# Six of eight blocks of the first row tile's output projection beside attention units 4 to 14, in a hybrid decoder layer

### Which function is being tuned?

```
h   = rms(x) * (1 + sc1) + sh1
z   = h @ w_in                           # nine slices of 256 columns
out_a, out_b, out_c                      # recurrence, short convolution, state space
out_d = attention(q, k, v)               # three dilated patterns, merged by their log sums
mix = [out_a, out_b, out_c, out_d], each group normalised, * out_norm
x   = x + g1 * (mix @ w_out)             # the output projection
h2  = rms(x) * (1 + sc2) + sh2
x   = x + g2 * moe(h2)                   # 4 groups x 8 experts, top 2
```

### What does the change do?

The load of `mixl` for tile 0 is placed at slot 0 instead of slot 43. Parts 0 to 2 of both halves of tile 0's projection leave slots 50 to 52 and 54 to 56 and are placed at slots 4, 6, 8 (half 0) and 10, 12, 14 (half 1), in each behind the slot's transposes and ahead of its `ap`. Part 3 of each half stays, at slots 53 and 57. POOL no longer waits for the first attention block ahead of the load of `wo`.

```diff
         def sample(u):
-            out = [("qb",)] if u == 4 else [("ldq", 3)] if u == 28 else []
+            out = [("mx", 0)] if u == 0 else [("qb",)] if u == 4 else [("ldq", 3)] if u == 28 else []
+            if 4 <= u < 16 and u % 2 == 0:
+                out.append(("p", 0, *divmod(u // 2 - 2, 3)))
             return out + SAMPLE.get(u - FIRST_SAMPLE, [])
...
-            out = [("p", i, j // 4, j % 4)] + out
+            early = [("mx", 0), *(("p", 0, q, part) for q in range(2) for part in range(3))]
+            out = [s for s in [("p", i, j // 4, j % 4)] + out if s not in early]
...
                 pool.wait_ge(S("v_mm"), NT)
-                pool.wait_ge(S("att_o"), AT["att_o"] + 1)
                 pool.dma_start(wo, A["w_out"]).then_inc(S("ld_wo"), 16)
```

### Where does the old version spend its time?

The page is one execution under the profiler, slowest core; times in us unless marked ns, Lnnn a source line. Parts: engine busy times, 40 slices in busy tenths (PEclk is TensorE's granted clock), DMA queues, the critical chain, the costliest instruction groups (busy, mean ns, idle before and its releaser), DMA issues.

```text
span 2402.2 us, 27992 instructions
## 1 busy us (share of the span) xinstructions
PE 2166.7 (90%) x7615; PEld 1092.0 (45%) x7616; DVE 852.5 (35%) x1969; ACT 562.8 (23%) x1110; POOL 284.8 (12%) x463
## 2 busy tenths in 40 slices
PE   3996999999989899999599299999999999999995
PEld 1343555544545665656244144444444444444342
DVE  3566554014572455565365511111111111111112
ACT  3410010225532434443122111111111111111111
POOL 0001020100010000001222211111111111111111
PEclk8998999999999589999899599999999999999998
DMA  9253131431546522223754635774479788687873
GB/s 376 93 215 60 54 70 54 169 98 70 136 161 192 180 65 104 100 91 139 246 209 156 216 128 162 274 251 150 155 262 335 268 325 321 215 309 270 308 251 70
DMA packets 122756, 438.91 MB, mean 183 GB/s; under 512 B 31955, under 2 KB 70579, under 8 KB 102115
## 3 DMA queue, kind: packets, MB, share of 16 engines
q1 hardware_dynamic: 92520, 309.99, 35.2%
q0 software_dynamic: 26032, 112.64, 17.4%
q10 hardware_dynamic: 4112, 15.14, 1.6%
HBM read 356.39 MB, written 83.10 MB: 183 GB/s over the span
## 4 chain that ended last, share of the span: by engine, by line
PE 77%; DVE 9%; DMA 5%; issue 4%; ACT 2%; POOL 1%; SPq 1%; DVEq 0%; ACTq 0%; POOLq 0%
PE bank L2550 20%; PE bank L2191 12%; PE bank L2578 10%; PE bank L2455 7%; PE bank L2554 4%; PE bank L2299 3%; PE bank L2354 3%; PE bank L2331 2%; PE bank L2581 2%; PE bank L2516 2%; PE bank L2341 2%; PE bank L2303 1%; PE bank L2271 1%; DMA arena<-xT 1%; DMA arena<-kc 1%
## 5 line engine op out<-in xcount | busy, mean ns | idle before, releaser
L2550 PE MATMUL bank<-arena 128*128 128x512 f32 x1120 | 491.0, 595 | 14.7 <-issue 14.7
L2191 PE MATMUL bank<-arena 128*128 128x512 f32 (+1 forms) x960 | 359.0, 533 | 9.6 <-ACTq L1066 9.6
L2550 PEld LDWEIGHTS bank<-arena 128*128 128x128 f32 x1120 | 211.9, 190 | 289.8 <-issue 289.8
L2578 PE MATMUL bank<-arena 128*128 128x512 f32 x560 | 249.6, 598 | 11.4 <-issue 11.2
L2191 PEld LDWEIGHTS bank<-arena 128*128 128x128 f32 x960 | 168.4, 191 | 193.9 <-issue 193.0
L2455 PE MATMUL bank<-arena 128*128 128x512 f32 x512 | 243.1, 599 | 0.0
L2083 DVE COPY arena<-bank 128x512 f32<-128x512 f32 x50 | 34.6, 693 | 550.3 <-PE bank L2565 550.3
L2578 PEld LDWEIGHTS bank<-arena 128*128 128x128 f32 x560 | 103.0, 189 | 135.1 <-issue 125.9
L2093 DVE TENSOR_TENSOR arena<-bank,arena 128x512 f32<-128x512 f32 (+1 forms) x50 | 34.5, 691 | 255.6 <-PE bank L2578 210.7
L2455 PEld LDWEIGHTS bank<-arena 128*128 128x128 f32 x512 | 87.8, 191 | 75.9 <-issue 75.8
L985 POOL DMA_INDIRECT o_y<-arena x50 | 79.3, 1586 | 307.5 <-issue 171.0
(11 more groups left out here) (475 smaller groups left out, 2562.2 us busy)
## 6 DMA issues: line engine op xcount, KB each, us to landing
arena<-wg SPq DMA_DIRECT2D x32, 2048.0 KB, 9.4
arena<-wu SPq DMA_DIRECT2D x32, 2048.0 KB
arena<-wd SPq DMA_DIRECT2D x32, 2048.0 KB, 8.1
arena<-mod_w SPq DMA_DIRECT2D x12, 2048.0 KB, 17.8
z_d<-arena ACTq DMA_DIRECT2D x12, 1056.0 KB, 6.4
arena<-z_d POOLq DMA_DIRECT2D x10, 1056.0 KB, 7.7
arena<-kc POOLq DMA_DIRECT2D x8, 1280.0 KB, 10.0
arena<-vc POOLq DMA_DIRECT2D x8, 1280.0 KB, 8.4
```

The source lines that it names most:

```text
L2191: ins = mm(bank[n % 2][:, 0:w], wz[:, i % 3, k, :], hT[:, k, t0:t0 + w], start=(k == 0), stop=(k == KT - 1))
L2550: ins = mm(bank[bk][:, :], xgT[:, s, k, :], m[w][:, k, :], start=(k == 0), stop=(k == KT - 1))
L2578: ins = mm(bank[4 + h][:, :], hhT[:, k, :], wd[w][:, k, 512 * h:512 * h + 512], start=(k == 0), stop=(k == 3))
```

### How long did it take before?

| | us |
|---|---|
| median of 3 runs | 2416.71 |
| lowest, highest run | 2412.31, 2418.26 |
| the profiled execution | 2403.83 |
| its span, first to last instruction | 2402.2 |
| PE busy in the span | 2166.7 (90%) |
| DVE busy | 852.5 (35%) |
| ACT busy | 562.8 (23%) |
| mean granted clock of PE | 0.946 |

### What did the forecast say?

PE was taken as the bound, with no gap where parts leave or arrive. 20.1 - 2.7 - 6.2 - 7.5 = +3.7 us took the profiled 2403.83 to 2407.5, the median 2416.71 to 2420; range 2410 to 2437.

### What happened to the run time?

Run time stayed within half a per cent, up by 0.49%.

| | us |
|---|---|
| before, median of 17 runs | 2415.95 (2409.61 to 2420.88) |
| after, median of 17 runs | 2427.00 (2420.64 to 2437.81) |
| ratio after to before | 1.0049, 95% interval 1.0036 to 1.0061 |

The medians lie 11 us apart, 0.46%; the ratio of the table says 0.49%. Its whole interval, 0.36% to 0.61%, lies above the 0.3% that the prediction could not tell from none: the change is slower. The time lies inside the range given (2410 to 2437) and 2 us above the likeliest case's own range (2413 to 2425), on the way to the first rival's 2433.

The account below looks back on a forecast made before the run.

Parts of the forecast that it names:

- the likeliest case: Whole kernel: clock comes up about the first moved part and is held; +3.7 us, own range 2413 to 2425, chance 0.46.
- the first rival: Beside narrow units 16 to 31: clock falls again, lost before unit 32; about +16 us, 2433, chance 0.36.
- The wait: Ahead of the first part at slot 4: PE waits 15.5 us for `wo`, bounds 13.3 and 17.2.
- The first part and units 6 to 15: After PE's wait: first part 3.6 us at low clock, then five wide pairs 19.6 against 18.55; late by 20.1.
- With the clock held: From about 811 to 864: granted clock stays at 1.00; sum +3.7 us, chance 0.46.
- units 32 to 49: Nine wide pairs at 2.4 us plus 5.9 for DVE's merge and smaller work: 27.5 against 33.7, so -6.2.
- Units 16 to 31: Eight narrow pairs, 2.2 us for the first two, 2.0 for the others: 16.4 against 19.1, so -2.7.
- Slots 50 to 57: Without six parts, DVE becomes the bound: 15.1 us against 22.57, so -7.5; bounds 12.2 and 18.5.
- The rule against the change: Attention without parts: transposes don't count as PE busy, so the clock would be lost, +16; set aside on trace rows.

Follow-up runs that it names:

- first repeat: The changed kernel run once more with nothing altered, for the clock: 2414.24 us.
- second repeat: The changed kernel run a second time more with nothing altered, for the clock: 2425.95 us.
- the wait alone: Kernel before with the change's early loads and PE waiting for `wo` at slot 4, no part moved: 2428.92 us, ratio 1.0052.
- the loads alone: Kernel before with only the change's early loads of mixer rows and `wo`; the six parts stay at slots 50 to 57: 2416.87 us, ratio 1.0007.

### Why the prediction came out as it did

| stretch | before | forecast | after | first repeat | second repeat |
|---|---|---|---|---|---|
| unit 2 to 6 (wait, first part) | 10.69 | 29.8 | 28.74 | 27.24 | 28.16 |
| 6 to 16 | 18.55 | 19.6 | 18.82 | 18.24 | 18.24 |
| 16 to 32 | 19.10 | 16.4 | 19.02 | 18.95 | 18.98 |
| 32 to 50 | 33.70 | 27.5 | 34.65 | 29.62 | 30.13 |
| 50 to 58 | 22.57 | 15.1 | 21.09 | 19.48 | 20.61 |
| lateness at 58 | 0 | 3.7 | 17.7 | 8.9 | 11.5 |

The time lies inside the stated range because the range took in the first rival. The likeliest case did not happen.

**The wait: right.** 14.21 us against 15.5 forecast, within its bounds. The runs order themselves by it: waits of 14.25, 14.21, 6.74, 1.95 and none go with ratios of 1.0052, 1.0049, 1.0036, 1.0010 and 1.0007. The wait alone costs what the change costs, the loads alone cost nothing that the times can tell, and a like move with little of the wait costs 0.10%. This is shown. The runs with extra products or with `wo` ahead of everything stand outside this row: there other work and other waits are added.

**The first part and units 6 to 15: right.** 3.75 us for the part (3.6), and five pairs in 18.8 us (19.6). The clock was up by the second part, 6.0 us after the first began; 5.5 was taken from the earlier trace rows.

**"With the clock held": this step failed.** The clock did not stay at 1.00 to 864. In all three profiles of the changed kernel it fell among units 22 to 25, before unit 32. That is the first rival's mechanism, at the place that it named. With it went 2.1 to 7.2 us of the forecast's gain in units 32 to 49. The fall came with PE still 97% busy and with no idle gap over 0.20 us, so the earlier trace rows, from which the chances were weighed, could not decide it: the forecast let PE's gaps decide, and they were the wrong thing to look at. It also read the clock beside attention alone from 790 to 862 only; at 862, still ahead of the first part, the same trace has it at 0.98.

**Units 16 to 31: a term that the forecast put at nothing.** The first four pairs took 8.19 us (forecast 8.4), the last four 10.83 in place of 8.0. Before, at the low clock as well, those took 8.84. So 0.8 us of the miss goes with the clock and 2.0 with DVE's wait for the block store, 2.79 to 2.86 us at unit 24 in all three profiles. That wait ends 10.7 to 10.8 us after POOL's first row load in each of them, and 10.6 us before the change. A faster PE only reaches it sooner. That the row loads hold the store up is likely; no run moved them.

**The first rival: right in mechanism, too dear on average.** It gave +16 with units 20 to 53 as slow as before. The profile above shows 17.7, and 19.2 at unit 50, where the rival had 19.5. The repeats show 8.9 and 11.5, as the clock can come up a second time, which neither case had. Their mean with it is 12.7 against the one, lucky, profile of before; 11.0 lie between the medians.

**Slots 50 to 57: the overlap was wrong.** Only 2.0 to 3.1 us came back where the clock was up for part of the time, 1.5 where it was down; 7.5 was forecast. Against the loads alone and the wait alone, where these slots took 24.5 and 24.4 us, it is 3.3 to 5.0. The forecast's 15.1 holds DVE's work alone, as if PE's two remaining parts were hidden behind it. They are not: PE waits 2.52 us for the merge (4.17 and 4.16 in the repeats), then DVE waits 4.31 us for PE, whose part 3 starts at the low clock (3.62 us). 15.1 and two parts of 1.72 make 18.5, the forecast's own upper bound; with one of them cold it is 20.4, and 19.5 to 21.1 were measured.

**The rule against the change.** The forecast set aside the Trainium skill's statement ("TensorE: Matmul & The Clock Gate", Part 4) that a transpose doesn't count as PE being busy in the way a product does. The clock fell beside units of which a good part is transposes, as it would by that rule, and the sum went towards the +16 that was worked out for it. But it also rose beside wide units (at 851 and 856 in the repeats), which have transposes in every unit too, and no run here changes the transposes alone. The earlier trace rows speak less against the rule than the forecast took from them: their 4.00 us with transposes alone are shorter than the 7 us that the clock held behind the last moved part. So the fall fits the rule and the rise does not; the cause is not shown.

What stays open: what makes the clock fall beside units 22 to 25, what decides whether it rises a second time, and whether the row loads hold up the block store that unit 24 waits for.

### What carries over to other kernels?

Price an early use of a weight first by when the weight can land: here the wait was the whole loss, and issuing the load sooner only moved the wait to the stores that were issued while it moved. Book a gain for a faster clock only as far as the profile shows that clock held beside the same kind of work, and look for what PE meets next when it runs ahead: here a store and DVE's merge. Don't count work as hidden behind another engine where the two take turns.

### What the hardware did that was not expected

- The clock fell from 1.00 to 0.50 after a stretch of 6.00 us with PE busy 5.80 and no idle gap over 0.20 us, and rose from 0.50 to 1.00 beside wide attention units alone (at 839, 851 and 856 in three profiles, and at 862 before). Before, it had stayed at 0.50 beside such units through 72 us with PE busy 69.47 us, and in one run here through 40.00 us with PE busy all of them (799 to 839). A busy share doesn't tell which way it goes.
- The four products added ahead of unit 4 brought the clock up each time (at 788 to 792), and each time it was lost again within 7 to 10 us: three times beside wide attention units, once in PE's wait ahead of them.
- While a 4096 KB load on POOL's queue moved, SP's queue took 9.75 us to issue one store, in place of 1.78.
